# Four transfers of 32 partitions in place of one of 128 for each weight chunk of a decoder layer

## The chip, the cores and the metric

The kernel runs on one Trainium2 chip, as one program on all 8 of its cores. The metric is the device time in microseconds (us) of the slowest core, for one execution, and less is better. Each core has a matrix engine (PE; its weight loads are shown apart as PEld), a vector engine (DVE), a scalar engine (ACT), GpSimd (POOL) and SyncE (SP), which here does nothing but issue DMA transfers. The transfers of a core are carried by 16 DMA engines. All data is float32.

## What is computed

One post-norm hybrid decoder layer with 256 positions and width 1024. One input projection gives queries, keys and values of 8 heads of 64 and two branches of a linear recurrent unit. Attention is causal with ALiBi slopes. The other half goes through a depthwise causal convolution of 4 taps, a gated linear recurrence over the positions and a GELU gate. Both halves are joined:

```python
proj = jnp.einsum('bsd,de->bse', x, w_in[l])                 # 1024 x 2560
q, k, v, xr, gr = jnp.split(proj, [...], axis=-1)
attn = moba_attention(q, k, v)
xr = causal_depthwise_conv(xr, conv_w[l], conv_b[l])
lru = rg_lru(xr, w_rg[l], b_rg[l], w_ig[l], b_ig[l], lru_lambda[l]) * jax.nn.gelu(gr)
mix = jnp.einsum('bse,ed->bsd', jnp.concatenate([attn, lru], axis=-1), w_out[l])
x = layer_norm(DEEPNORM_ALPHA * x + mix, ln1_g[l], ln1_b[l])
h = jnp.square(jax.nn.relu(jnp.einsum('bsd,df->bsf', x, w_up[l]) + b_up[l]))
h = jnp.einsum('bsf,fd->bsd', h, w_down[l]) + b_down[l]
x = layer_norm(DEEPNORM_ALPHA * x + h, ln2_g[l], ln2_b[l])
```

## The kernel before

Each core makes the output of 32 of the 256 positions. It computes keys, values and the recurrence for all positions up to its own by itself, so the cores exchange nothing, and each core reads all weights from HBM: 46 chunks of 1 MB each (128 partitions of 2048 float32, so 8 KB to a partition, and a chunk lies in HBM as 128 rows of 8 KB one after the other). Chunks 0 to 9 are the input projection (`w_in`), 10 to 13 `w_out`, 14 to 29 `w_up` and 30 to 45 `w_down`.

The chunks go through a ring of 17 slots in SBUF (`RING = 17`, `slot(n)` is slot n modulo 17). SP runs one loop over all chunks. Before it issues chunk n, for n of 17 or more, it waits until the chunk 17 before has been used by PE (`used(n - RING)`, L193). Each slot has its own semaphore (`slot_in`), which a transfer raises by 16 when it has landed, once by each of the 16 DMA engines, and PE waits for it before the chunk's first matmul (`arrived(n)`). Ahead of chunk 1, SP issues the input `xt` (1 MB), the small tensors `rows` (4 partitions) and `par`, and behind chunk 1 the gate weights. The last chunk is issued in four pieces by columns, each over all 128 partitions and with a semaphore of its own (L197).

PE's stages follow the chunks. L256 is the projection by channels (recurrence branch and keys), L302 the rows of a core's own positions, L322 the values, L369 the output projection, L391 the up projection (`up`), L409 the down projection (`down`), L423 and L429 the last chunk (`down_apart`). A few transposes of an identity matrix (L446, `keep_busy`) stand between the last down steps. Behind the last chunk comes a short chain of small operations: the sums, the second layer norm, and the output transfer (L203).

Of the kernel before, what the change touches and what calls it, by code (L numbers as in the profile page):

```python
# [23 lines left out]
P = 128  # L24
# [18 lines left out]
RING = 17  # L43
# [20 lines left out]
def hybrid_layer(nc, xt_d, w_in_d, w_out_d, w_up_d, w_dn_d, gate_d, par_d, rows_d, out_d):  # L64
    with ExitStack() as ctx:
# [3 lines left out]
        def sem(name):  # L69
            return ctx.enter_context(nc.semaphore(name))  # L70
# [49 lines left out]
        slot_in = [sem(f"slot_in{n}") for n in range(RING)]  # L120
# [31 lines left out]
        def slot(n):  # L152
            return ring[:, n % RING, :]

        def arrived(n):

            return slot_in[n % RING], 16 * (n // RING + 1)

        def used(n):

            if n < K0:
                return xr_ok, 2 * (n - XR0 + 1)
            if n < Q0:
                return k_ok, 2 * (n - K0 + 1)
            if n < V0:
                return q_ok, 1
            if n < GR0:
                return v_ok, 2
            if n < OUT0:
                return gr_ok, 1  # L170
            if n < UP0:
                return mix_used, n - OUT0 + 1
            if n < DN0:
                return up_used, n - UP0 + 1
            return down_used, n - DN0 + 1
# [4 lines left out]
        @block.sync  # L180
        def _(sy):

            sy.dma_start(slot(0), w_in_d[0]).then_inc(slot_in[0], 16)
            sy.dma_start(xt[:, :, :], xt_d).then_inc(xt_in, 16)
            sy.dma_start(rows, rows_d).then_inc(rows_in, 16)
            sy.dma_start(par[:, :], par_d).then_inc(par_in, 16)
            for n in range(1, N_CHUNKS):
                src = (w_in_d[n] if n < OUT0 else w_out_d[n - OUT0] if n < UP0 else w_up_d[n - UP0] if n < DN0
                       else w_dn_d[n - DN0])
                if n == RING - 2:  # L190
                    sy.wait_ge(spread_ok, N_ROWS // 512)
                if n >= RING:
                    sy.wait_ge(*used(n - RING))  # L193
                if n == N_CHUNKS - 1:

                    for h, c in enumerate([slice(0, D)] + [slice(D + G * a, D + G * b) for a, b in LAST]):
                        sy.dma_start(slot(n)[:, c], src[:, c]).then_inc(last_in[h], 16)  # L197
                else:
                    sy.dma_start(slot(n), src).then_inc(slot_in[n % RING], 16)  # L199
                if n == 1:  # L200
                    sy.dma_start(gate_c, gate_d).then_inc(gate_in, 16)
            sy.wait_ge(y_ok, 1)
            sy.dma_start(out_d, y[:, :]).then_inc(out_done, 16)  # L203
            sy.wait_ge(out_done, 16)
# [41 lines left out]
        def _(pe):  # L246
# [13 lines left out]
            for j in range(JT):  # L260
                pe.wait_ge(*arrived(XR0 + j // 2))
                if j == 2:
                    pe.wait_ge(spread_w_ok, 3)
                    pe.wait_ge(rows_in, 16)
                    spread_rows(0)
                if j >= 2:
                    pe.wait_ge(xr_out, j - 1)
                channels(XR0 + j // 2, j, bank[j % 2][:, 0:SEQ], xr_ok)

            def keys(j):  # L270
                pe.wait_ge(*arrived(K0 + j // 2))
                if j >= 2:
                    pe.wait_ge(k_out, j - 1)
                channels(K0 + j // 2, j, bank[2 + j % 2][:, 0:SEQ], k_ok)
# [20 lines left out]
            def own_rows(chunk, dst, done):  # L295

                for k in range(KT):
                    if k % 4 == 0:
                        pe.wait_ge(*arrived(chunk + k // 4))
                    w = slot(chunk + k // 4).rearrange("p (k c) -> p k c", k=4)  # L300
                    for g in range(G):
                        i = pe.matmul(dst[g * OWN:(g + 1) * OWN, 0:P], xt[:, k, FIRST_OWN:],  # L302
                                      w[:, k % 4, g * P:(g + 1) * P], start=k == 0, stop=k == KT - 1)
                i.then_inc(done, 1)
# [483 lines left out]
```

## Time and profile before

| | us |
|---|---|
| median of 2 runs | 162.92 (162.81 to 163.03) |
| the profiled execution, its own time | 163.59 |
| its span on the slowest core, first to last instruction (core 5) | 161.9 |
| spans of the eight cores | 159.1 to 161.9 |

Busy in that span: PE 121.7 us (75%), PEld 64.4 (40%), DVE 32.5 (20%), ACT 30.1 (19%), POOL 5.6 (3%). HBM read: 49.60 MB. Busy time is the time in which an engine works on an instruction; the DMA share is the mean busy share of the 16 DMA engines. The profiled execution took 1.7 us more than its span, and 0.7 us more than the median.

### The profile page before, as it was taken

The numbers are of one execution on the slowest core, as the hardware profiler recorded it, in microseconds if no ns is written. First come the engines' busy times: TensorE is split into PE (matmuls) and PEld (weight loads), VectorE is DVE, ScalarE is ACT, GpSimd is POOL, SyncE is SP. The second block draws the span as 40 slices with busy tenths as digits, with TensorE's granted clock in tenths as the row PEclk, the third lists the DMA queues.
The fourth block names the chain that finished last, engine by engine and source line by source line (L and its number), as shares of the span: only waits on it lengthen the run. The fifth ranks groups of instructions, "written<-read, shape, count | busy, mean of one in ns | idle before, by whom it ended". The sixth has DMA issues, their size and how long they took to land.

```text
span 161.9 us, 2102 instructions; the slowest of 8 cores (159.1 to 161.9 us)
## 1 busy us (share of the span) xinstructions
PE 121.7 (75%) x905; PEld 64.4 (40%) x905; DVE 32.5 (20%) x92; ACT 30.1 (19%) x58; POOL 5.6 (3%) x21
## 2 busy tenths in 40 slices
PE   0009999999999899999579954667935476558992
PEld 0007868568888644466312210012311121112451
DVE  0006029940020476303320300012000000000023
ACT  3000020320499824243200010000100000000000
POOL 7000600000000000000000000000000000000000
PEclk9999999968999999999969997555675555555598
DMA  4999999999999999999999999999999999999900
GB/s 130 215 302 320 336 338 338 346 287 342 348 358 316 340 336 340 338 334 326 338 342 322 360 310 340 318 350 358 308 312 308 350 338 368 310 334 321 278 35 32
DMA packets 7649, 49.87 MB, mean 308 GB/s; under 512 B 980, under 2 KB 1364, under 8 KB 1748
## 3 DMA queue, kind: packets, MB, share of 16 engines
q1 hardware_dynamic: 7640, 49.74, 93.8%
q8 instruction: 7, 0.11, 0.2%
q14 instruction: 2, 0.02, 0.0%
HBM read 49.60 MB, written 0.13 MB: 307 GB/s over the span
## 4 chain that ended last, share of the span: by engine, by line
PE 47%; DMA 46%; SPq 3%; DVE 1%; issue 1%; ACT 0%; ACTq 0%
DMA ring<-w_dn_dram 22%; PE bank L256 20%; DMA ring<-w_up_dram 18%; PE bank L322 9%; DMA xt<-xt_dram 7%; SPq L199 3%; PE bank L249 3%; PE bank L409 3%; PE bank L302 2%; PE bank L289 2%; PE bank L369 2%; PE bank L446 2%; PE bank L391 1%; PE bank L356 1%; PE bank L429 1%; PE bank L336 1%
## 5 line engine op out<-in xcount | busy, mean ns | idle before, releaser
L256 PE MATMUL bank<-xt,ring 128*128 128x256 f32 x128 | 32.6, 419 | 12.1 <-DMA xt<-xt_dram 12.1
L409 PE MATMUL bank<-ring,decay 128*32 128x256 f32 x240 | 27.3, 592 | 13.3 <-DMA ring<-w_dn_dram 13.2
L256 PEld LDWEIGHTS bank<-xt,ring 128*128 128x128 f32 x128 | 26.9, 212 | 18.0 <-DMA xt<-xt_dram 12.1
L391 PE MATMUL bank<-ring,root 128*32 128x512 f32 x128 | 18.8, 723 | 6.9 <-DMA ring<-w_up_dram 6.4
L409 PEld LDWEIGHTS bank<-ring,decay 128*32 128x32 f32 x240 | 8.4, 149 | 29.2 <-DMA ring<-w_dn_dram 20.1
L322 PE MATMUL bank<-ring,xt 128*128 128x512 f32 x32 | 14.2, 595 | 0.0
L391 PEld LDWEIGHTS bank<-ring,root 128*32 128x32 f32 x128 | 3.7, 122 | 19.9 <-DMA ring<-w_up_dram 11.7
L700 DVE COPY z_flat<-bank 128x256 f32<-128x256 f32 x1 | 0.4, 424 | 45.7 <-PE bank L409 45.7
L322 PEld LDWEIGHTS bank<-ring,xt 128*128 128x128 f32 x32 | 5.9, 191 | 7.1 <-issue 7.1
L551 ACT ACTIVATE z_sq<-z_flat 128x128 f32<-128x128 f32 x1 | 0.3, 310 | 40.6 <-DVE z_flat L704 40.6
L549 ACT COPY decay<-bank 128x512 f32<-128x512 f32 x2 | 1.2, 587 | 32.9 <-PE bank L398 32.9
L688 DVE TENSOR_TENSOR gate_r<-bank,spread 128x512 f32<-128x512 f32 x2 | 1.4, 692 | 25.0 <-PE bank L391 25.0
L601 DVE SCALAR_TENSOR_TENSOR xc<-xrp,par,xc 128x256 f32<-128x256 f32 x12 | 5.8, 485 | 0.4
L249 PE MATMUL bank<-ring,spread_w 4*128 4x512 f32 x10 | 4.8, 608 | 0.0
L492 ACT COPY xrp<-bank 128x256 f32<-128x256 f32 x4 | 1.5, 374 | 14.1 <-PE bank L256 14.1
L617 DVE TENSOR_TENSOR gate_i<-gate_i,xc 128x1024 f32<-128x1024 f32 x1 | 1.2, 1224 | 13.4 <-ACT gate_i L507 13.4
L302 PE MATMUL bank<-ring,xt 128*32 128x128 f32 x128 | 3.9, 274 | 0.0
L446 PE MATMUL bank<-ident 128*128 128x128 f32 x15 | 3.8, 381 | 0.0
L302 PEld LDWEIGHTS bank<-ring,xt 128*32 128x32 f32 x128 | 3.4, 110 | 1.1 <-issue 1.1
L369 PE MATMUL bank<-ring,cat 128*32 128x256 f32 x64 | 3.7, 380 | 0.0
L289 PE MATMUL bank<-xc,gate_w 128*128 128x256 f32 x16 | 3.6, 379 | 0.0
L446 PEld LDWEIGHTS bank<-ident 128*128 128x128 f32 x15 | 2.1, 186 | 3.7 <-issue 3.7
(137 smaller groups left out, 86.0 us busy)
## 6 DMA issues: line engine op xcount, KB each, us to landing
ring<-w_up_dram SPq DMA_DIRECT2D x16, 1024.0 KB, 27.7
ring<-w_dn_dram SPq DMA_DIRECT2D x15, 1024.0 KB, 34.7
ring<-w_in_dram SPq DMA_DIRECT2D x10, 1024.0 KB, 21.9
ring<-w_out_dram SPq DMA_DIRECT2D x4, 1024.0 KB, 35.1
xt<-xt_dram SPq DMA_DIRECT2D x1, 1024.0 KB, 10.8
ring<-w_dn_dram SPq DMA_DIRECT2D x1, 512.0 KB, 33.0
prob<-gates_dram SPq DMA_DIRECT2D x1, 256.0 KB, 13.0
ring<-w_dn_dram SPq DMA_DIRECT2D x1, 256.0 KB, 31.7
```

The lines of the kernel that those rows point to most:

```text
L199: sy.dma_start(slot(n), src).then_inc(slot_in[n % RING], 16)
L249: pe.matmul(bank[2 + n][:, :], spread_w[:, :], rows[:, 512 * n:512 * (n + 1)], start=True, stop=True).then_inc(spread_ok, 1)
L256: i = pe.matmul(dst, w[:, j % 2, k, :], xt[:, k, :], start=k == 0, stop=k == KT - 1)
L289: i = pe.matmul(bank[(0, 1, 6, 7)[j]][:, n * SEQ:(n + 1) * SEQ], gate_w[:, n, j, :], xc[:, j * SEQ:(j + 1) * SEQ], start=True, stop=True)
L302: i = pe.matmul(dst[g * OWN:(g + 1) * OWN, 0:P], xt[:, k, FIRST_OWN:], w[:, k % 4, g * P:(g + 1) * P], start=k == 0, stop=k == KT - 1)
L322: i = pe.matmul(bank[4 + s][:, :], xt[:, k, s * P:(s + 1) * P], w[:, k % 4, :], start=k == 0, stop=k == KT - 1)
L336: i = pe.matmul(bank[2 + n][g * OWN:(g + 1) * OWN, 0:SEQ], qt[:, h, :], kt[:, h // 2, :], start=True, stop=True)
L369: i = pe.matmul(bank[3][g * OWN:(g + 1) * OWN, 0:QW], cat[:, k, :], w[:, n % 2, g * QW:(g + 1) * QW], start=n == 0, stop=n == KT - 1)
L391: i = pe.matmul(bank[4 + u][g * OWN:(g + 1) * OWN, :], x1_t[:, k % 2, (k // 2) * OWN:(k // 2 + 1) * OWN], w[:, g, :], start=k == 0, stop=k ...
L409: i = pe.matmul(bank[1][g * OWN:(g + 1) * OWN, 0:QW], h_t[:, u, b, g0 * OWN:(g0 + 1) * OWN], w[:, g * QW:(g + 1) * QW], start=False, stop= ...
L446: pe.transpose(bank[7][:, 0:P], ident[:, :], ident[:, :])
L601: V.scalar_tensor_tensor(dst, xrp[:, j, t:t + SEQ], par[:, c:c + 1], bias_t[:, j, :] if t == 0 else dst, ALU.mult, ALU.add).then_inc(conv_ ...
```

## The change

Every chunk but the last is issued as four transfers of 32 neighbouring partitions each, in ascending order. The bytes, their order in HBM and their places in SBUF stay the same. All four raise the slot's semaphore by 16, so PE waits for 64 per use of the slot. The last chunk and the other inputs are issued as before.

```diff
         def arrived(n):
 
-            return slot_in[n % RING], 16 * (n // RING + 1)
+            return slot_in[n % RING], 64 * (n // RING + 1)
...
-            sy.dma_start(slot(0), w_in_d[0]).then_inc(slot_in[0], 16)
+            def load(n, src):
+
+                for first in range(0, P, P // 4):
+                    r = slice(first, first + P // 4)
+                    sy.dma_start(slot(n)[r], src[r]).then_inc(slot_in[n % RING], 16)
+
+            load(0, w_in_d[0])
...
-                    sy.dma_start(slot(n), src).then_inc(slot_in[n % RING], 16)
+                    load(n, src)
```

## Rows read from the trace of the kernel before

**Rows 1.** The page, part 2: 40 equal slices of the span (4.05 us each).

```profile
PE   0009999999999899999579954667935476558992
PEclk9999999968999999999969997555675555555598
DMA  4999999999999999999999999999999999999900
GB/s 130 215 302 320 336 338 338 346 287 342 348 358 316 340 336 340 338 334 326 338 342 322 360 310 340 318 350 358 308 312 308 350 338 368 310 334 321 278 35 32
```

**Rows 2.** Busy time by stretch: granted clock, DMA share and GB/s stand last.

```profile
1.00:12.00 11.00, 0.00 (x0) 0.00 (x0) 0.00 (x0) 1.09 (x1) 2.53 (x9) 1.00 0.89 230
12.00:150.00 138.00, 113.14 (x807) 60.25 (x808) 29.95 (x81) 28.11 (x54) 2.65 (x7) 0.80 1.00 333
150.00:157.00 7.00, 7.00 (x84) 3.00 (x82) 0.48 (x2) 0.00 (x0) 0.00 (x0) 0.75 0.55 169
154.50:155.50 1.00, 1.00 (x15) 0.64 (x19) 0.00 (x0) 0.00 (x0) 0.00 (x0) 1.00 0.19 66
```

**Rows 3.** The chain that ended last, pieces: start us, us, what.

```profile
1.24 10.79 DMA xt<-xt_dram
...
77.53 28.85 DMA ring<-w_up_dram
...
113.59 35.02 DMA ring<-w_dn_dram
```

**Rows 4.** The page, parts 5 and 3: PE's waits for data, and the packets.

```profile
L409 PE MATMUL bank<-ring,decay 128*32 128x256 f32 x240 | 27.3, 592 | 13.3 <-DMA ring<-w_dn_dram 13.2
L391 PE MATMUL bank<-ring,root 128*32 128x512 f32 x128 | 18.8, 723 | 6.9 <-DMA ring<-w_up_dram 6.4
DMA packets 7649, 49.87 MB, mean 308 GB/s; under 512 B 980, under 2 KB 1364, under 8 KB 1748
```

**Rows 5.** SP's issues in order of time: start us, us, what, count.

```profile
0.81 0.38 SPq L183 DMA_DIRECT2D ring<-w_in_dram  x1
4.19 7.80 SPq L199 DMA_DIRECT2D ring<-w_in_dram  x8
12.03 11.55 SPq L199 DMA_DIRECT2D ring<-w_out_dram  x4
```

**Rows 6.** The ring's transfers, duration of an issue in ns: all of `w_up`; those issued between 6 and 8 us; between 70.5 and 71 us, with its landing; the last two pieces, with theirs.

```profile
L199 SPq DMA_DIRECT2D ring<-w_up_dram x16: 327/328/4444, 23.6 to 77.5; - x16
...
L199 SPq DMA_DIRECT2D ring<-w_in_dram x4: 471/746/758, 5.5 to 7.6; - x4
...
L199 SPq DMA_DIRECT2D ring<-w_up_dram x1: 328/328/328, 70.8 to 70.8; - x1
...
DMA to landing us min/median/max: 16.1/16.1/16.1
...
L197 SPq DMA_DIRECT2D ring<-w_dn_dram x2: 2480/2778/3075, 131.2 to 134.3; - x2
...
DMA to landing us min/median/max: 22.7/24.1/25.5
```

**Rows 7.** The longest wait of SP for a free slot: us in total, times, longest.

```profile
SPq L199 <- PE bank L322: 15.3, 1, 15.3
```

**Rows 8.** The page, part 6: KB each, median us from issue to landing.

```profile
ring<-w_dn_dram SPq DMA_DIRECT2D x15, 1024.0 KB, 34.7
```

## The prediction, made before the changed kernel was timed

> **What bounds the kernel now.** I read the page's 40 slices first [rows 1]. PE is busy in nine tenths or more of most slices up to about 77 us and then thins out, while the DMA row stands at 9 from the second slice to the last but two. The table by stretches says the same with a rate: from 12 to 150 us the DMA engines were never without work (share 1.00) and moved 333 GB/s [rows 2], 20.8 GB/s for each of the 16. The chain that ended last begins with the input's landing, goes through PE's projections, and from 77.5 us on is made of two long stretches of weights under way, 28.9 and 35.0 us [rows 3]. PE's idle time agrees: it waited 6.4 us for `w_up` and 13.2 us for `w_dn` chunks [rows 4]. So PE has some 20 us to spare, and the end is set by the stream of weights: it begins at 0.81 us [rows 5], its last piece was issued at 134.3 and landed 22.7 us later, at 157.0 [rows 6], and the small operations behind it take the 4.9 us to 161.9. The execution took 1.7 us more than the span, 163.59 in all; the median of the runs is 0.7 below that. I sum against 163.59 and take 0.7 off at the end.
>
> **What the change touches.** 45 of the 46 chunks are quartered, 45 x 1.0486 = 47.2 MB of the 49.6 that are read. At today's 333 GB/s those take 141.7 us of the stream, 3.15 us a chunk. Everything else in the stream (15.3 us: the start, the input, the last chunk) stays.
>
> **SP's issues.** 135 issues are added. One that meets no full queue takes 328 ns [rows 6], so 44 us in all, spread over a queue that would otherwise wait. In the early rush, issues took 471 to 758 ns [rows 6]; if a quarter takes as long as a whole transfer did, four of them make 3.03 us, just under the 3.15 us that a chunk's data needs. Behind that, the issues of `w_out` took 11.55 us for four, 2.9 us each [rows 5]: SP waits for room in the queue there, and four short issues fit into that wait. I take 0, cover: the queue's backlog; without cover it is the second rival. At the start three issues of 0.38 us stand before that of `xt` [rows 5], so PE may begin up to 1.1 us later. This is hidden by PE's 20 us of waits; 1.1 us if they were gone, 0 taken.
>
> **Completions.** Each transfer ends in 16 small writes to the semaphore, so there are 2160 more, 135 for each DMA engine, beside 7649 packets now [rows 4]. No row prices one. From above: if all of the gap between the mean of 333 and the best slice's 368 GB/s [rows 1, 2] came from the some 44 completions that each engine makes between 12 and 150 us, that is 138 x (1 - 333/368) = 13.1 us, 0.30 us each, and 135 more would cost 40 us. From below it is nothing. The nearest row is the end of the stream: there the last 128 KB pieces land, with eight times as many completions to a byte, and the three engines still at work (share 0.19 of 16) moved 66 GB/s, 21.7 each [rows 2], no less than the 20.8 of the long stretch. So I take 0 and keep the rest for the range.
>
> **Waits and slots.** SP still waits once per chunk, for the same slot, so nothing queued behind that wait changes. Its longest such wait is 15.3 us [rows 7], and the chunk issued behind it, at 70.8 us, landed after 16.1 us [rows 6], 13 us more than its own 3.15: the engines had that much left to do. From issue to landing takes 34.7 us at most times [rows 8], which is 11 transfers. If the queue holds 11 transfers and not so many bytes, SP would now be only 2.75 chunks ahead, 8.7 us; still more than the engines can empty between two issues, since by then the slots are free long before. I take 0. PE waits for the whole chunk as before, so the finer pieces give it nothing earlier.
>
> **Which partitions are written together.** This is the term that decides. Now the 16 engines write 128 partitions side by side, eight each. In a quarter they all write into 32 partitions, two each. If the way into SBUF is divided by partition, then only part of it serves a quarter, and the engines on one part share it. No transfer of 32 partitions stands in the trace, so I bound it from both sides. The upper bound is no loss: 333 GB/s, 0 us. For the lower, a part of the way that serves eight partitions has shown 368/16 = 23 GB/s in the best slice [rows 1]; with half the parts at work at a time, that is 8 x 23 = 184 GB/s, 256.5 us for the quartered chunks, +114.8 us.
>
> The Trainium skill speaks against this change in just this place. SBUF — State Buffer, section "Door 1: The DMA port swizzle", says that a transfer reaches 16 ports by its partition number, that partitions 0 to 31 (and 0 to 63) reach only the eight even ones, and 64 to 127 the odd ones, and gives 189 GB/s measured for 32 partitions at 1 MiB. By that figure alone the quartered chunks would take 250 us, an estimate. Its section "Can I just issue two DMAs to hit both halves?" adds that two transfers at once to either half brought 6% over one. No row here shows either.
>
> Between the ends, the engines' being out of step matters. The first two quarters and the last two of a chunk may use different halves of the way, and two engines that share a part lose nothing while one is in the first half and the other in the second. They are out of step today: over the last 7 us their mean share is 0.55, and at 155 us three of 16 still work [rows 2], so they end some 3 to 5 us apart, more than half a chunk's 1.6 us. Take as f how far two such engines are apart, from 0 (in step) to 1 (half a chunk): a half takes them 2 - f times what it takes one alone. On the average of all f that is 1.5. But the chunk is there only with its last engine, and SP's queue fills as the slowest one empties it; so the slowest of the eight pairs sets the pace, nearer 2, and I take 1.85. For the rate of one part: at least 23 (above); at 31.2 the average pair would lose nothing (31.2 x 16 / 1.5 = 333). I take the middle, 27. Then 16 x 27 / 1.85 = 234 GB/s, 201.7 us for 47.2 MB, +60. Fully in step at 27 it is 216 GB/s, 218.5 us, +76.8; out of step by chance at 27, 288 GB/s, 163.9 us, +22.
>
> **The sum.** 163.59 + 0 (issues) + 0 (start) + 0 (completions) + 0 (slots) + 60 (the way into SBUF) - 0.7 = 223 us. The chain behind the last landing stays at 4.9 us; PE's granted clock in its two slices is 0.9 and 0.8 [rows 1], and what a longer thin stretch ahead of it may take from that isn't counted.
>
> **Rivals.** First, nothing binds: the engines have buffers enough, or the way isn't divided so, and the stream keeps 333 GB/s. For it speaks that an engine moves about as much nearly alone (21.7) as in the crowd (20.8) [rows 2], so an engine, and not a shared way, could be what is full. Result 163, within 161.5 to 166. The skill's page DMA: Bandwidth & Descriptors, section "Rules for kernel authors", says that transfers to disjoint halves run on the same 16 engines one behind the other; taken by itself, that rule gives this same result.
>
> Second, SP sets the pace: quarters cost SP so much that four take longer than 3.15 us, which begins at 0.79 us each, against 0.33 free and up to 0.76 in the rush [rows 6]. At 1.0 us each it is 4.0 us a chunk, 45 x 0.85 = +38, about 201 us. The trace would show SP never waiting for room and the DMA share falling.
>
> Third, on the other side, faster: the lag of the slowest engines goes. Over the last 7 us the share is 0.55 [rows 2], so with all 16 ending together they would end after 3.85 of the 7 us, 3.2 us earlier. That needs an engine to be slow because of its own eight partitions or rows, which the quarters deal out afresh; it decides if the sharing above costs less than 3.2 us. Result 159.7. Against it: each engine still gets a sixteenth of each quarter, so one that is slow by itself stays so.
>
> **How the numbers follow.** The way into SBUF with a loss of over 2%: 0.62, of which most between 185 and 246 us. SP's pace, or dear completions (up to +40): 0.06. Nothing binds: 0.22. Faster by levelling: 0.10. The likeliest is the first, 223 us. The range must reach to the case without loss, and up to in step at 27 (240 us) and a little further for a part slower than 27: 162 to 245, which leaves out about 0.1 below and 0.08 above. Its own range, for the likeliest case alone, is 190 to 245. Two per cent, about 3.3 us, is what can be told from no change: faster 0.09, same 0.23, slower 0.68.
>
> **What the changed profile would show.** If I am right, the GB/s row of the long stretch falls to between 210 and 290 with the DMA share still near 1.00, the chain becomes weights under way almost from the start, PE's waits for the ring grow by about the difference, and SP still waits for room. A share below 0.9 with SP busy all the time would be the second rival; 333 GB/s as before the first; a share over 0.8 between 150 us and the last landing the third. I am wrong if two transfers into different halves overlap so well, through buffers or through engines falling into opposite step, that the HBM side stays what is full.

## The result, and the profile after

The changed kernel took 229.3 us (median of 11 runs, 224.3 to 231.8) against 163.4 us for the kernel before on the same chips (10 runs). The ratio is 1.382, 95% interval 1.371 to 1.393. It is formed from undisturbed (fast) runs alone, of which the changed kernel has only two, because its cores differ among themselves; over all runs the medians stand at 1.404. The profiled execution took 228.44 us with a span of 226.7, 64.8 more than the span before.

First the page, part 2, of the changed kernel, on its slowest core. The slices are 5.7 us long now.

```profile
PE   0099999998999855433453535345543345335883
PEclk9999997999999965555555565556555555555556
DMA  6999999999999999999999999999999999999970
GB/s 150 279 220 213 221 221 228 221 224 224 227 228 228 230 224 227 227 230 228 230 228 231 224 230 227 228 231 227 228 224 226 227 228 228 221 227 231 226 202 23
DMA packets 9810, 49.89 MB, mean 220 GB/s; under 512 B 3140, under 2 KB 3524, under 8 KB 3908
```

Against [rows 1], the DMA row is as full as before and the rate under it has dropped by a third, from the third slice on, and is flat. The second slice, in which the whole input `xt` arrives among the first chunks, still has 279. The table by stretches says how much, and one row of another core shows that the slowest is no exception (all eight are between 226 and 231):

```profile
12.00:150.00 138.00, 97.02 (x584) 50.32 (x587) 28.17 (x77) 27.49 (x53) 2.65 (x7) 0.74 1.02 226
...
12.00:150.00 138.00, 98.33 (x589) 50.95 (x589) 28.16 (x77) 27.49 (x53) 2.65 (x7) 0.75 1.02 228
```

In [rows 2] the same stretch had a share of 1.00 at 333 GB/s. The engines are at work all the time and get two thirds done; they don't wait for orders. That can be checked on SP's side, in the rows of the ring's transfers (duration of an issue in ns, least, median, most; the last piece with its landing) and in the page's part 6 (KB each, median us to landing):

```profile
L187 SPq DMA_DIRECT2D ring<-w_up_dram x64: 310/1109/2000, 41.8 to 115.1; - x64
L187 SPq DMA_DIRECT2D ring<-w_in_dram x40: 373/422/1655, 0.8 to 21.1; - x40
...
L203 SPq DMA_DIRECT2D ring<-w_dn_dram x1: 3422/3422/3422, 194.0 to 194.0; - x1
...
DMA to landing us min/median/max: 26.8/26.8/26.8
...
ring<-w_dn_dram SPq DMA_DIRECT2D x61, 256.0 KB, 33.2
```

The median issue takes 422 ns in the first 21 us, while there is still room, and 1109 where the queue is full: 4 x 1.11 = 4.4 us, near the 4.6 us that 1 MB takes at 226 GB/s. SP waits for room, and the stretch from issue to landing is 33.2 us for a quarter, nearly what it was for a whole chunk [rows 8]. PE's side is the mirror (what it waited for, us, times, longest; then the page's row of the up projection):

```profile
PE bank L397 <- DMA ring<-w_up_dram: 37.4, 15, 3.3
PE bank L415 <- DMA ring<-w_dn_dram: 32.9, 14, 2.8
...
L397 PE MATMUL bank<-ring,root 128*32 128x512 f32 x128 | 30.3, 1039 | 37.8 <-DMA ring<-w_up_dram 37.4
```

These waits are 70.3 us against the 19.6 before [rows 4]. The rest of the 64.8 us doesn't appear as waiting, because PE's work itself stretched, from 121.7 to 136.2 us busy. Its granted clock was mostly 0.9 or more up to the 14th slice; in the 15th PE's busy share fell from 0.8 to 0.5 and the clock to 0.6, and from the 16th on the clock is 0.5 or 0.6, about its lower level (1.2 GHz in place of 2.4). An up matmul takes 1039 ns in place of 723. In these stages that costs nothing by itself, as PE waits for the next chunk anyway.

The chain of waits must be read with care. By line it gives SP's issues 77% of the span:

```profile
SPq L187 77%; DMA ring<-w_dn_dram 15%; PE bank L415 1%; PE bank L429 0%; PE bank L474 0%; PE bank L479 0%; DVE y L724 0%; SPq L207 0%; SPq L190 0%; PE bank L435 0%; SPq L191 0%; SPq L192 0%; DVE z_flat L710 0%; ACT dev L560 0%; DVE r_dev L721 0%
```

That is the blocked time of an instruction that waits for room, which the chain can't follow further. Only the rows above (422 ns with room, 1109 ns blocked, DMA share 1.02) tell that SP isn't the cause.

At the end, the last piece was issued at 194.0 us and landed 26.8 later, at 220.8 against 157.0 before. So the stream takes 63.8 of the 64.8 us. The other 1.0 is in what comes behind it (5.9 us against 4.9), where PE's clock now stands at 0.5 and 0.6 in the last two slices; it was 0.9 and 0.8 [rows 1].

### The profile page after: what moved, and what is told of

The parts are those of the page before. It is cut to its first block, busy times and chain, and to the rows that moved or that the text cites. A ratio compares the mean times of both kernels' runs of the same rounds, so it can differ in the third digit from the quotient of the medians.

```text
span 226.7 us, 2237 instructions; the slowest of 8 cores (222.6 to 226.7 us)
## 1 busy us (share of the span) xinstructions
PE 136.2 (60%) x905; PEld 65.6 (29%) x905; DVE 32.5 (14%) x92; ACT 30.0 (13%) x58; POOL 5.6 (2%) x21
## 4 chain that ended last, share of the span: by engine, by line
SPq 77%; DMA 15%; issue 4%; PE 2%; DVE 0%; ACT 0%; DVEq 0%; ACTq 0%
SPq L187 77%; DMA ring<-w_dn_dram 15%; PE bank L415 1%; PE bank L429 0%; PE bank L474 0%; PE bank L479 0%; DVE y L724 0%; SPq L207 0%; SPq L190 0%; PE bank L435 0%; SPq L191 0%; SPq L192 0%; DVE z_flat L710 0%; ACT dev L560 0%; DVE r_dev L721 0%
## 5 line engine op out<-in xcount | busy, mean ns | idle before, releaser
L397 PE MATMUL bank<-ring,root 128*32 128x512 f32 x128 | 30.3, 1039 | 37.8 <-DMA ring<-w_up_dram 37.4
L415 PE MATMUL bank<-ring,decay 128*32 128x256 f32 x240 | 28.8, 621 | 32.9 <-DMA ring<-w_dn_dram 32.9
L397 PEld LDWEIGHTS bank<-ring,root 128*32 128x32 f32 x128 | 3.2, 138 | 62.3 <-DMA ring<-w_up_dram 61.4
L555 ACT COPY decay<-bank 128x512 f32<-128x512 f32 x2 | 1.2, 586 | 77.5 <-PE bank L404 77.5
L452 PE MATMUL bank<-ident 128*128 128x128 f32 x15 | 4.5, 439 | 0.0
L490 ACT COPY spread<-bank 128x512 f32<-128x512 f32 x5 | 2.9, 586 | 2.2 <-PE bank L255 2.2
## 6 DMA issues: line engine op xcount, KB each, us to landing
ring<-w_dn_dram SPq DMA_DIRECT2D x61, 256.0 KB, 33.2
```

The costliest lines, as they stand in the source:

```text
L397: i = pe.matmul(bank[4 + u][g * OWN:(g + 1) * OWN, :], x1_t[:, k % 2, (k // 2) * OWN:(k // 2 + 1) * OWN], w[:, g, :], start=k == 0, stop=k ...
L415: i = pe.matmul(bank[1][g * OWN:(g + 1) * OWN, 0:QW], h_t[:, u, b, g0 * OWN:(g0 + 1) * OWN], w[:, g * QW:(g + 1) * QW], start=False, stop= ...
L452: pe.transpose(bank[7][:, 0:P], ident[:, :], ident[:, :])
L490: nc.scalar.copy(spread[:, 512 * b:512 * (b + 1)], bank[2 + b][:, :]).then_inc(spread_out, 1)
```

## The experiments

All times are medians, with the kernel before on the same chip beside them. The theory was that the partitions written together decide. The rivals were the number of transfers, completions and issues, SP's pace, the reads, and a bound elsewhere.

**Four transfers of 32 partitions, spread.** Each takes every fourth partition.

```diff
-                for first in range(0, P, P // 4):
-                    r = slice(first, first + P // 4)
-                    sy.dma_start(slot(n)[r], src[r]).then_inc(slot_in[n % RING], 16)
+                for q in range(4):
+                    r = slice(q * (P // 4), (q + 1) * (P // 4))
+                    sy.dma_start(slot(n)[q::4], src[r]).then_inc(slot_in[n % RING], 16)
...
 def _chunks(a, n):
-    return np.ascontiguousarray(a.reshape(n, P, CHUNK))
+    return np.ascontiguousarray(a.reshape(n, P // 4, 4, CHUNK).transpose(0, 2, 1, 3).reshape(n, P, CHUNK))
```

> Four transfers of 32 partitions per chunk as in the change, each from 32 neighbouring rows of HBM (the chunk's rows are stored in the order in which they are read), but into every fourth partition, so that each transfer spreads over all 128. Count, size, completions, queue and the reads are those of the change; only which partitions are written together differs. If the way into SBUF by partition is the cause: 163 to 168 us and over 320 GB/s in the long stretch. If the number of transfers, completions or SP's issues is the cause, or the reads from 32 neighbouring rows: 225 to 232 us as in the change.

Measured: 162.4 us against 160.9, ratio 1.010 (1.007 to 1.013). Its table and packets:

```profile
12.00:150.00 138.00, 116.23 (x819) 61.63 (x819) 29.96 (x81) 28.04 (x54) 2.66 (x7) 0.78 0.99 336
DMA packets 9810, 49.89 MB, mean 311 GB/s; under 512 B 3140, under 2 KB 3524, under 8 KB 3908
```

The packets are those of the changed kernel to the last one, and the rate is about that of the kernel before (333 on another chip, where that kernel takes 163.4 us in place of 160.9). This settles it: transfers, completions and issues together cost at most the 1.0% (1.5 us), and the rest of the loss is in which partitions a transfer names.

**Four transfers of 32 neighbouring partitions, from strided rows.** The counterpart, in which only the reads differ from the change.

```diff
-                    sy.dma_start(slot(n)[r], src[r]).then_inc(slot_in[n % RING], 16)
+                    sy.dma_start(slot(n)[r], src[q::4]).then_inc(slot_in[n % RING], 16)
```

> The change with only the reads altered: 32 neighbouring partitions per transfer, but from every fourth row of the chunk in HBM (the rows are stored accordingly). Way into SBUF: 222 to 232 us, no change. If the 16 engines reading one stretch of 256 KB at a time were the cause: near 163 us.

Measured: 230.1 us against 160.9, ratio 1.421 (1.408 to 1.433), 226 GB/s from 12 to 150 us. The order of the reads doesn't matter.

**Halves.** Two transfers of 64 neighbouring partitions.

```diff
-                for first in range(0, P, P // 4):
-                    r = slice(first, first + P // 4)
+                for first in range(0, P, P // 2):
+                    r = slice(first, first + P // 2)
```

A use of a slot now raises its semaphore by 32.

> Two transfers of 64 partitions per chunk. Way into SBUF, divided so that partitions 0 to 63 share one half of it: the engines write the same sequence of halves as in the change, so about 222 to 232 us, as with quarters. If 0 to 31 and 32 to 63 have ways of their own: about 163 us. If the loss goes by the number of added transfers (45 in place of 135): a third of it, about 185 us.

Measured: 227.8 us (two runs, 225.0 and 230.6) against 160.9, and in the table:

```profile
12.00:150.00 138.00, 96.38 (x580) 49.91 (x580) 28.16 (x77) 27.46 (x53) 2.65 (x7) 0.74 1.02 223
```

A third of the added transfers has the whole of the loss. So a transfer that takes in 32 to 63 as well reaches no more of the way than one over 0 to 31 alone; all 128 together do, so 64 to 127 must bring the rest. The count of transfers is out once more.

**Eighths.** Transfers of 16 neighbouring partitions (`P // 8`, a total of 128 for a slot).

> Eight transfers of 16 partitions per chunk. If a run of 16 partitions reaches a quarter of the way, and all engines are in step on it, a quarter of the parts at 28.4 GB/s each (the change's 227 GB/s over eight) make 114 GB/s: 47.2 MB take 415 us, some 435 us in all. If the engines spread over the phases: 230 to 350. If the number of transfers set the time (315 added in place of 135): some 310 us. If quarters of 32 were slow for another reason than the way, no rule gives a number.

Measured: 306.7 us (two runs, 295.0 and 318.3) against 160.4. By the number alone that fits two cases, engines spread over the phases (230 to 350) and a price for each transfer (some 310). The second is out, by the spread quarters and the halves, and because the rate isn't constant (core 6, GB/s of its 40 slices):

```profile
GB/s 115 227 134 137 140 134 152 148 150 162 164 168 175 182 175 181 178 189 183 179 175 173 170 179 167 179 172 173 174 174 180 173 181 189 189 205 205 200 226 50
```

It begins near 137, somewhat above the 114 of a quarter of the way with all engines on it, and climbs to 205. The transfers are the same all along, so a fixed price for each can't do this. That the engines spread better and better over the eight phases would; it is argued here, and looked at once more below.

**Quarters in alternate order.** 0 to 31, 64 to 95, 32 to 63, 96 to 127.

```diff
-                for first in range(0, P, P // 4):
-                    r = slice(first, first + P // 4)
+                for q in (0, 2, 1, 3):
+                    r = slice(q * (P // 4), (q + 1) * (P // 4))
```

> The change with its quarters in the order 0 to 31, 64 to 95, 32 to 63, 96 to 127, so that the half of the way changes after two rows of an engine (16 KB) in place of four. If engines stay in step however short the phase is: 222 to 232 us. If the buffers between engine and SBUF hold some 10 KB, they smooth a part of the shorter phase: 190 to 215.

Measured: 211.9 us (210.9 to 212.9) against 160.4. The same four transfers in another order cost 1.32 times the kernel before in place of the change's 1.40 (both from medians). The number lies in the range of the second case, but it doesn't show buffers, as the cores did different things. Spans:

```profile
core 0: 178.7 us, clock 0.763
...
core 7: 209.1 us, clock 0.712
```

Core 0 by slices of 4.5 us:

```profile
GB/s 147 248 263 218 259 257 248 259 255 248 260 255 249 275 297 303 308 317 314 321 312 315 319 314 317 315 315 321 310 317 319 319 319 314 323 332 332 258 166 29
```

One program, one execution: core 0 moved 248 to 260 GB/s for the first 55 us, then went to some 317 within a few slices and stayed, while core 7 kept 247 from 12 to 150 us. So a core can get most of its rate back without any change in what it transfers. A fixed buffer would not wait 55 us and then help one core of eight; engines that begin in step and fall out of it would. Whether buffers have a part in the 247 of the other cores, above the change's 226, stays open.

The changed kernel does it too, if seldom: in three of its other executions one core had a span of 191.3, 197.7 or 204.3 us, while the slowest core took 227 to 228. The metric doesn't show this, since it is the time of the slowest of eight cores.

**A lag put in by hand.** Three kernels with halves try to make this happen, and a fourth is a control. Chunk 1 alone is cut unevenly, so that some engines get more of it than others. All four had two runs each.

```diff
+                if n == 1:
+                    for first in range(0, 32, 8):
+                        r = slice(first, first + 8)
+                        sy.dma_start(slot(n)[r], src[r]).then_inc(slot_in[n % RING], 16)
+                    r = slice(32, P)
+                    sy.dma_start(slot(n)[r], src[r]).then_inc(slot_in[n % RING], 16)
+                    return
```

> Halves of 64 partitions again (227.78 us), but chunk 1 alone is issued as four transfers of 8 partitions (0 to 7, 8 to 15, and so on to 31) and one of 96. If a transfer of 8 partitions is carried by half of the 16 engines, those are set half a chunk (32 KB each) behind the others, once. If the loss comes from engines that share a part of the way being in step, and the two that share it are from different groups of eight, they now work on opposite halves: with nothing that pulls them back, near 165 us; if they drift together again soon, 215 to 230. If a half of the way is slow whatever the step (for example since transfers never overlap), 228 us.

Measured: 234.8 us against 160.4. Its control goes to 64 in place of 32:

> The control of the run before: eight transfers of 8 partitions for chunk 1 and one of 64, so that the same engines are set a whole chunk (64 KB each) behind and meet the others on the same half again. In-step theory: 222 to 230 us. If the odd start alone changes the time, it is the same as the run before.

Measured: 234.9 us. Both are some 7 us above plain halves (on another chip) and gained nothing. Then the cleaner lag, `[slice(q, 32, 4) for q in range(4)]`, and the shorter one, `(0, 8)` for the first partitions:

> Halves of 64 partitions again, and chunk 1 again started unevenly, with a cleaner lag than before. In the earlier try each transfer of 8 neighbouring partitions reached only two parts of the way, so four of them held half of the engines up for about a whole period of 4.6 us (two halves of 2.3) in place of half of one, and they met the others on the same half. Here the four are partitions 0, 4, ... 28, then 1, 5, ... and so on, eight parts each, so that the lag is four rows, some 1.3 us, half a chunk at full speed. In-step theory: the engines that share a part stay on opposite halves: 165 to 195 us. If halves are slow whatever the step: 228 to 235 us.

Measured: 230.6 us against 162.9, 224 GB/s from 12 to 150 us.

> The same aim in another way: chunk 1 as two transfers of 8 neighbouring partitions (0 to 7, 8 to 15) and one of 112. By the earlier tries each such transfer holds its eight engines up by some 1.15 us, two by 2.3 us, half a period at the slow pace. In-step theory: 165 to 215 us, less sure, as the lag in rows is two and not four. Otherwise 228 to 235 us.

Measured: 231.4 us against 162.9, ratio 1.420 (1.407 to 1.433), 223 GB/s. Three lags and a control, no gain.

**What one packet took.** The traces keep, for every DMA packet, its size and how long it took, though not its engine. A chunk cut by partition, or not at all, moves in packets of 8 KB, one for each partition. If two engines share a part of the way, their packets take about twice as long as a packet of an engine alone. So engines out of step would leave some short packets among the long ones, and engines in step none. The 8 KB packets that started in the stretch named:

| kernel, core | stretch, us | mean, ns | median, ns | under 500 ns |
|---|---|---|---|---|
| before, 5 | 12 to 150 | 392 | 309 | 83% |
| spread quarters, 4 | 12 to 150 | 383 | 309 | 85% |
| the change, 4 | 12 to 150 | 582 | 579 | 1 of 3766 |
| halves, 6 | 12 to 150 | 593 | 591 | 0 of 3713 |
| alternate order, 7 | 12 to 150 | 533 | 531 | 9% |
| alternate order, 0 | 12 to 55 | 523 | 521 | 23% |
| alternate order, 0 | 70 to 150 | 417 | 418 | 99.6% |
| eighths, 6 | 12 to 50 | 914 | 953 | 5.5% |
| eighths, 6 | 240 to 280 | 663 | 667 | 0.1% |
| the four with a lag, slowest cores | 20 to 150 | 588 to 596 | 588 to 595 | 0 |

Before, two thirds of the packets take at most 350 ns. In the change not one does, on any of the eight cores from 12 to 150 us; on the slowest core practically every one takes nearly twice 309. So the engines that share a part had it together all the time: they are in step. That a half of the way is slow whatever the step is ruled out by core 0 of the alternate order. On this core of the alternate order the packets get shorter as its rate rises, from 523 to 417 ns, and in the eighths from 914 to 663. The lags also have an answer now. From 20 us on no packet was short in any of the four, so no lag between sharing engines was left by then, and these runs say nothing against the step as the cause. Whether the uneven chunk never parted the engines that share, or they had drawn together again by then, stays open, since no record names the engine.

**Columns.** Four transfers over all 128 partitions, each with a quarter of the columns.

```diff
-                for first in range(0, P, P // 4):
-                    r = slice(first, first + P // 4)
-                    sy.dma_start(slot(n)[r], src[r]).then_inc(slot_in[n % RING], 16)
+                for first in range(0, CHUNK, CHUNK // 4):
+                    c = slice(first, first + CHUNK // 4)
+                    sy.dma_start(slot(n)[:, c], src[:, c]).then_inc(slot_in[n % RING], 16)
```

> Four transfers per chunk, each over all 128 partitions and a quarter of the columns (2 KB to a partition in place of 8). Transfers, completions and issues as in the change, all partitions together, smaller packets. Way into SBUF: 163 to 170 us. Number of transfers or completions: 225 us or more. If small packets cost by themselves, something between, with shorter and less efficient packets.

Measured: 180.3 us against 160.9, ratio 1.118 (1.110 to 1.126), at 295 GB/s with a share of 0.99. This is the "between" of the third case. It has 27090 packets where the change has 9810. From the second slice to the 38th the rate ranges from 223 to 377 GB/s, so it isn't one steady price per packet, and no run here parts it further. This way of cutting 1 MB costs much less than the change and much more than the spread quarters.

**Only the first 14 chunks quartered.**

```diff
             def load(n, src):
+                if n >= UP0:
+                    sy.dma_start(slot(n), src).then_inc(slot_in[n % RING], 64)
+                    return
```

> Only chunks 0 to 13 (the input and output projections) are quartered, the other 31 are whole. In the profile of the kernel before, the chain that ended last lies in PE until 77.5 us, in this part. If the stream of weights sets the end from the first chunk on, the price of quartering is the same wherever it is paid: 14 of 45 chunks at 1.46 us, +20, about 181 us. If PE is the bound there, as that chain reads, it is hidden: about 161 us.

Measured: 184.2 us (two runs) against 162.9, ratio 1.130 (1.124 to 1.136): +21.3 where the stream theory had +20 and the other 0. Its slices of 4.6 us, core 5:

```profile
GB/s 147 244 236 187 216 221 221 221 226 216 223 225 221 219 223 226 207 397 296 343 336 338 349 345 336 352 334 338 349 338 322 345 332 334 340 340 322 279 168 29
```

The step at the 17th and 18th slice (some 77 us) is where the last quartered chunk ends; from there the old rate is back at once. It also settles how to read the chain before, which lay in PE up to 77.5 us: PE was busy there, and still a slower stream in that part moved the end by the full price.

**Spread quarters, chunks 0 and 1 whole.** `if n < 2: sy.dma_start(slot(n), src).then_inc(..., 64)`, else `slot(n)[q::4], src[q::4]`.

> Quarters spread over every fourth partition (162.4 us, 1.0% over the kernel before), but chunks 0 and 1 whole, and the rows read from where they lie in HBM. If the 1% is the later start (the input was issued 2.1 us later there), it goes: ratio 1.000. If it is SP's pace (0.6 us an issue) or the completions, it stays at 1.005 to 1.012.

Measured: 164.6 us against 162.9, ratio 1.010 (1.006 to 1.014). The later start isn't the 1%. SP's row shows what is left:

```profile
L189 SPq DMA_DIRECT2D ring<-w_up_dram x64: 469/594/1587, 34.9 to 89.3; - x64
...
DMA to landing us min/median/max: 12.6/18.1/24.6
```

A spread quarter takes SP 0.59 us, 2.4 us a chunk against 3.15 of data. SP gets ahead slowly, and a transfer lands 18.1 us after its issue where it was 34.7 [rows 8], so the queue is only about half as full. It didn't run dry, though. The slices between 73 and 81 us dip to 296 and 306 GB/s, but the DMA share stays at 0.99 there:

```profile
73.00:82.00 9.00, 6.36 (x104) 4.13 (x104) 3.24 (x14) 2.03 (x6) 0.00 (x0) 0.95 0.99 301
```

The completions have a price in the packet records: each is a packet of 4 bytes, and these take 9 ns on average in the kernel before (853 of them) and here (2917). 129 more for each engine make 1.2 us, an estimate, of the 1.7 us that this kernel lost. No run takes them away by themselves, and what makes the dip isn't shown.

No version beats the kernel before.

## Why the prediction was right, and where it missed

**The bound** was read rightly: the stream of weights sets the end, and it does so from the first chunk on. The prediction was 223 us and the measured time 229.3, inside the range of the likeliest case (190 to 245). Of the signs asked for, the rate fell to 226 at a full share, PE's waits for the ring grew by 50.7 us, and SP still waited for room. The chain didn't show weights under way from the start, but SP's blocked issues (77%), which are the same stream seen from the queue.

**SP's issues, completions, slots, start**, all taken as 0: together they are at most 1.5 us by the spread quarters. The upper bound of 0.30 us for a completion was far too high: 9 ns. The input was issued 1.4 us late (2.62 us in place of 1.24), a little more than the 1.1 allowed for; by the last experiment a late start isn't what costs the 1%.

**The queue** doesn't hold 11 transfers. A quarter lands after 33.2 us, as a whole chunk did; at 226 GB/s that is 7.5 MB, 29 quarters (an estimate). The aside in the prediction that SP might be only 8.7 us ahead was wrong, and without effect.

**The way into SBUF** is the term that carried the sum, and it was rightly named: +60 forecast. At 226 GB/s and not 234, the 47.2 MB take 208.8 us, 67 more than the 141.7 before. The end of the stream moved by 63.8, so the rest of the stream took some 3 us less. The term had two factors, and both were too low. The one on step was 1.85, where the packets show 2: no engine had its part alone. The one on the rate of a part was 27 GB/s, where two packets of 8 KB in 582 ns make 28.2. With only the first put right the sum's term is the prediction's own +76.8, with only the second about +52; that the two errors pull against each other is luck, and the time came out closer than its parts.

The page's figure of 189 GB/s for 32 partitions in one transfer (the Trainium skill, SBUF — State Buffer, "Door 1: The DMA port swizzle") doesn't show in a steady stream here, where it is 226; its division does: halves of 64 lose as much as quarters, and every fourth partition loses 1%. What the same page of the Trainium skill says under "Can I just issue two DMAs to hit both halves?", that two such transfers gain 6%, fits blocks in ascending order, where many transfers were queued to both halves and the rate stayed at a half's. It doesn't fit the alternate order, where seven cores had 247 to 257 GB/s and one 316 from 70 us on; there the measurement decides.

**The step argument** was the weakest one. I took a spread of 3 to 5 us in the engines' ends as a sign that they would be out of step, and hedged with 1.85. They run in step for the whole stream instead. How far apart engines end when most of their packets are as short as in the kernel before was no sign of how they run when they share. In shorter phases engines do get out of step, in part or nearly wholly (core 0 of the alternate order, the eighths), and what keeps them in it or lets them out isn't shown.

**The tail** grew by 1.0 us, which the sum had left uncounted, though the prediction names it.

**The rivals.** Nothing binds: out, by the rate. SP's pace: out, as its free issues took 0.42 us, below the 0.79 from which it decides, and by the spread quarters, which cost it more (0.59) and lose 1%. Dear completions: out, by the same run. Levelling: it was there. Over the last 7 us before the last landing the share is 0.83, where it was 0.55 [rows 2], so the engines ended closer together, as I had asked a levelled stream to show. The some 3 us that the rest of the stream took less are about the 3.2 that this rival had; that they come from it is not shown by a run, and they are far less than the loss.

```profile
213.80:220.80 7.00, 5.92 (x50) 2.60 (x54) 0.16 (x1) 0.00 (x0) 0.00 (x0) 0.50 0.83 214
```

## What to carry to other kernels

When the DMA share is at 1.00, look at the rate beside it: the share stayed and a third of the rate went. A load should name partitions from all over SBUF at once; if it must be cut by partition, cut it with a stride (every fourth) and not in blocks, and don't count on blocks queued behind each other to fill the whole way: in ascending order they ran in step on one half of it at a time. To see whether engines share something, look at what single packets take, and not at the share. A stage that PE seems to bound isn't free for slower loads if all loads are one queue that never runs dry.

## What the runs showed of the hardware

- 32 or 64 neighbouring partitions in ascending order take 222 to 234 GB/s per core from 12 to 150 us, every fourth partition 330 to 337, a transfer over all 128 332 to 334. 16 neighbouring ones take 134 to 205, by slice. All eight cores loaded at once.
- A packet of 8 KB takes 309 ns at the median with 128 or spread partitions (26.5 GB/s for an engine) and 579 in the change. On the profiled cores the sharing engines stay in step for some 200 us when the half of the way changes every four of their packets.
- The order of the blocks matters: blocks that change the half each time (0, 64, 32, 96) reached 247 to 257 GB/s on seven cores from 12 to 150 us and, after some 55 us, about 317 on the eighth.
- A completion, a packet of 4 bytes, takes 9 ns of an engine's time, and 17 in the change.
- An issue on SP with room ahead takes 328 ns at the median for all of `w_up` before (128 partitions) and 422 for the first forty quarters of 32 neighbouring partitions; the least are 327 and 310, so these two may differ only by the state of the queue. A quarter over every fourth partition takes 594 almost always.
- From issue to landing behind a full queue takes about 35 us with transfers of 1 MB, 42 with 512 KB, 33 with 256 KB and 33 with 128 KB. With each kernel's rate that is some 11, 18, 29 and 43 transfers, from 11.6 MB down to some 5.7, so neither count nor bytes stay the same. Counted in packets (one for each partition and 16 completions) it is some 1590, 1430, 1370 and 1390. These are estimates; they suggest a queue that is full by the number of its packets.
